# A decoder layer on eight cores: the first stage's token blocks as 258, 258 and 512 columns in place of 512, 258 and 258

**Trace summary.** The page is one execution under the profiler, slowest core; times in us unless marked ns, Lnnn a source line. Parts: engine busy times, 40 slices in busy tenths (PEclk is TensorE's granted clock), DMA queues, the critical chain, the costliest instruction groups (busy, mean ns, idle before and its releaser), DMA issues.

```text
span 1300.0 us, 20183 instructions; the slowest of 8 cores (1295.6 to 1300.0 us)
## 1 busy us (share of the span) xinstructions
PE 1237.4 (95%) x7540; PEld 683.7 (53%) x7678; DVE 695.6 (54%) x1353; ACT 567.1 (44%) x1088; POOL 108.9 (8%) x148
## 2 busy tenths in 40 slices
PE   2989999999999998999999999999999999999997
PEld 1544655667666645666644444455444444444443
DVE  2674244778423566666754334577433475556534
ACT  2764357655222246544532337665212264444112
POOL 6251000000000000000000000000000000000000
PEclk9979999999999999999999999999999999999999
DMA  9995405585978274433457652532825573324602
GB/s 164 181 207 89 66 3 73 91 132 75 165 173 131 48 147 71 93 55 68 75 140 153 145 97 40 91 65 39 189 40 91 101 125 63 69 33 80 99 16 114
DMA packets 35158, 126.65 MB, mean 97 GB/s; under 512 B 2804, under 2 KB 3060, under 8 KB 35064
## 3 DMA queue, kind: packets, MB, share of 16 engines
q0 software_dynamic: 28144, 101.61, 47.3%
q1 hardware_dynamic: 6920, 23.73, 5.4%
HBM read 214.34 MB, written 8.39 MB: 171 GB/s over the span
## 4 chain that ended last, share of the span: by engine, by line
PE 86%; DVE 4%; DMA 4%; ACT 3%; issue 2%; POOL 1%; ACTq 0%; DVEq 0%; POOLq 0%
PE psum L558 49%; PE psum L886 12%; PE psum L806 8%; PE psum L707 4%; PE psum L857 4%; DMA arena<-xin 2%; PE psum L580 2%; DMA wslot<-w_ada 1%; PE psum L541 1%; PE psum L674 1%; DVE arena L1446 1%; PE psum L747 1%; PE psum L748 1%; PE psum L522 1%; ACT sqj L1078 0%
## 5 line engine op out<-in xcount | busy, mean ns | idle before, releaser
L558 PE MATMUL psum<-arena,wslot 128*128 128x512 bf16 (+1 forms) x3919 | 710.1, 336 | 11.6 <-ACT arena L981 4.1
L558 PEld LDWEIGHTS psum<-arena,wslot 128*128 128x128 bf16 x4000 | 387.3, 98 | 304.4 <-issue 13.7
L1007 ACT ACTIVATE arena<-psum,pcol_t 128x512 bf16<-128x512 f32 (+2 forms) x180 | 105.5, 599 | 223.3 <-PE psum L558 221.7
L886 PE MATMUL psum<-wslot,arena 128*128 128x512 bf16 x688 | 151.7, 379 | 2.2 <-ACT arena L981 1.4
L806 PE MATMUL psum<-arena,wslot 128*128 128x512 bf16 (+1 forms) x630 | 115.4, 336 | 0.5
L964 ACT ACTIVATE sqj<-arena 128x1024 bf16<-128x1024 f32 (+3 forms) x50 | 52.6, 1053 | 138.1 <-DVE arena L1689 99.7
L886 PEld LDWEIGHTS psum<-wslot,arena 128*128 128x128 bf16 x704 | 68.7, 98 | 83.8 <-issue 1.7
L1158 ACT ACTIVATE arena<-arena 128x1028 f32<-128x1028 f32 (+3 forms) x48 | 47.4, 987 | 117.4 <-DVE arena L1656 117.4
L806 PEld LDWEIGHTS psum<-arena,wslot 128*128 128x128 bf16 x640 | 62.4, 97 | 48.7
L1654 DVE SCALAR_TENSOR_TENSOR arena<-arena,pcol_t 128x1028 f32<-128x1028 f32 (+3 forms) x48 | 57.5, 1198 | 41.8 <-ACT arena L1157 41.8
L1007 ACT ACTIVATE arena<-psum 128x512 f32<-128x512 f32 (+1 forms) x110 | 53.6, 506 | 25.3 <-PE psum L558 25.3
(11 more groups left out here) (203 smaller groups left out, 1182.3 us busy)
## 6 DMA issues: line engine op xcount, KB each, us to landing
wslot<-w_in POOLq DMA_DIRECT2D x32, 1024.0 KB, 12.9
wslot<-w_ada POOLq DMA_DIRECT2D x12, 1024.0 KB, 13.9
wslot<-w_up_a POOLq DMA_DIRECT2D x10, 1024.0 KB, 10.7
wslot<-w_up_g POOLq DMA_DIRECT2D x10, 1024.0 KB, 14.0
arena<-xin SPq DMA_DIRECT2D x16, 512.0 KB, 16.1
wslot<-w_down POOLq DMA_DIRECT2D x8, 1024.0 KB, 10.3
y<-arena SPq DMA_DIRECT2D x16, 512.0 KB, 2.8
xt<-xin SPq DMA_DIRECT2D x10, 512.0 KB, 3.9
```

The source lines that it names most:

```text
L558: ins = pe.matmul(psum[:, b, 0:n], lhsT=w[:, k, col0:col0 + 128], rhs=K.hT[:, k, t0:t0 + n], start=(k == 0), stop=(k == 7))
L886: ins = pe.matmul(psum[:, b, :], lhsT=K.act[jj][:, t0:t0 + 128], rhs=w[:, jj % 8, :], start=(jj == 0), stop=(jj == NFF - 1))
L1007: act.activation(out=out[:, t0:t0 + n], in_=psum[:, P.of(name + (i,)), 0:n], func=func, **kw)._wait_ge(*T.at("psum", *name, i)).then_inc(* ...
```

**Old kernel.**

- time, median of 3 runs: 1302.2 us (lowest 1301.73)
- profiled execution: time, span: 1301.02 us, 1300.0 us (slowest of 8 cores)
- PE busy: 1237.4 us, 95%
- DVE, ACT, POOL busy: 695.6, 567.1, 108.9 us
- chain that ended last: PE 86%, DVE 4%, DMA 4%, ACT 3%, issue 2%
- all matmuls of the token blocks in line 558: x3919, 710.1 us busy, 11.6 us idle before them
- matmuls of the token blocks in line 806: x630, 115.4 us busy, 0.5 us idle before them

**Computes.**

```python
def mixer(h, ...):
    proj = h @ w_in + b_in
    xin, bg, cg, q, k, v, o, ig, fg, gate_c, gate_m = jnp.split(proj, ...)
    p_conv = (bg * causal_dwconv(cg * xin, conv_mix_w)) @ w_proj_conv
    hm = sigmoid(o) * rmsnorm(mlstm_chunkwise(q, k, v, ig, fg), mlstm_head_g)
    z = sigmoid(gate_c) * p_conv + sigmoid(gate_m) * (hm @ w_proj_mlstm)
    return z @ w_out

def conv_ffn(h, w_up, conv_ffn_w, w_down):
    a, gt = jnp.split(h @ w_up, 2, axis=-1)
    return (silu(causal_dwconv(a, conv_ffn_w)) * gt) @ w_down

h = rmsnorm(x, g_norm_mix) * (1 + sc1) + sh1
x = x + gt1 * mixer(h, ...)
h = rmsnorm(x, g_norm_ffn) * (1 + sc2) + sh2
x = x + gt2 * conv_ffn(h, ...)
return rmsnorm(x, g_final)
```

**Modification.** The first stage's 1028 columns are cut at other places. The number of blocks, of matmuls and of columns stays; what changes is which of the three blocks is the long one, and so what "first block" means in the two lists above, which token groups a block touches, and the times from which `mix_orders` makes its order. The second stage's blocks (512 and 512) are left as they are.

```diff
-TBS = [[(C0 - HAL, 512), (C0 - HAL + 512, 258), (C0 - HAL + 770, 258)], [(C0, 512), (C0 + 512, 512)]]
+TBS = [[(C0 - HAL, 258), (C0 - HAL + 258, 258), (C0 - HAL + 516, 512)], [(C0, 512), (C0 + 512, 512)]]
```

**After the run.** Run time went up by 0.51%.

| | before | after |
|---|---|---|
| time, median | 1301.97 us | 1307.38 us |
| ratio after to before, 95% interval | | 1.0051 [1.0039, 1.0062], so 5.1 to 8.1 us more |
| span of the cores, profiled execution | 1295.6 to 1300.0 us | 1302.8 to 1306.2 us |

The medians are of six runs each; three of these twelve were disturbed, with times of 1461 us and more, and are left out of the ratio.

A forecast was written before the change was run, and what follows sets the result against it. The prediction took TensorE, busy 95% of the span, to bound the kernel. It summed 1302.2 + 1.7 (prefix passes) + 0.2 (up projections) and a little for the mixing part to about 1304.5 us, range 1300 to 1309.

The forecast's parts named there:

- the three terms: Forecast losses in the first stage: +1.7 us between the prefix passes, +0.2 at the up projections, a little for the mixing part.
- The gap between the prefix passes: Before pass 1: two first blocks of k give 1.74 us less filler, pass 1 can't start earlier; about +1.7 us.
- The start of the up projections: TensorE's wait for line 981: ScalarE free about 3.3 us earlier, filler 3.5 us shorter, wait stays about 2 us; +0.2.
- when ScalarE comes free: At the up projections: chains of 2.7 us instead of 3.9 and a shorter first block free ScalarE about 3.3 us earlier.
- few waits exist there: Mixing part: order shifts by less than a block, last block's eviction grows, but few waits exist; 0 to +2 us allowed.
- Merge, output and down projection: Merge, output projection and down projection were said to have slack at their seams; no term in the sum.
- The late loads: Strongest way to a clearly slower time: weight slots freed later, several loads landing behind TensorE's need, up to 1330 us.

**Why it became slower, and where the prediction held.**

The forecast was 1304.5 us (1300 to 1309), 2.3 us more than before, from lost filler: work that TensorE does while it would otherwise wait. The kernel went from 1301.97 to 1307.38 us, a ratio of 1.0051 [1.0039, 1.0062]. The direction and the kind of cause were right, two of the three terms were too small. That the time lies inside the range is partly luck: the range was wide enough, but the loss is more than twice the one forecast, and its largest part, in the mixing part, stood in the sum with 0.4 us.

**Main cause.** TensorE's work is the same; what grew is its waiting. This kernel runs the first block of a unit ahead of several waits, as work to cover them. A first block of 258 columns in place of 512 covers about 0.85 us less (1.69 us for two), and the columns taken from it come later, where there is no wait to cover. What ends the wait comes no earlier between the prefix passes, 0.2 us earlier in the mixing part, and 1.9 us earlier at the up projections, where four first blocks cover some 3.4 us less. This was undone or done alone in three places of the first stage: between the two prefix passes it costs 1.7 us, at the start of the up projections 1.1 us at an unchanged clock, and in the mixing part the cut of the convolution's units, made alone, costs 2.8 us. The mixing part lost 3.4 us in all; with its old order put back it still lost 2.6 us, so the new order, which the widths also set, accounts for the other 0.8. The sum of the three stretches is 6.2 us; the ratio says 5.1 to 8.1 us.

**The gap between the prefix passes: right, +1.7 us.** The forecast was that pass 1 cannot start earlier, since VectorE's emptying of an accumulator releases it, and that two first blocks of k lose 2 x 0.87 us. From the gates to the state the cores took 27.54 us before and 29.23 us after, 1.69 us more on every core, and the wait ahead of pass 1 grew from 0.5 to 2.2 us. From pass 0 to the gates, with that wait in it, both kernels took 40.5 to 40.6 us: pass 1 came no earlier, and the columns taken from the two blocks of k ran behind the gates. In the kernel after, the granted clock was 1.00 from 100 us to the end of this stretch on every core. With the blocks of k alone cut as before, both were back (27.54 and 0.5 us).

**The start of the up projections: the step that failed is when ScalarE comes free.** TensorE waits there for line 981, which ScalarE reaches behind two chains of eviction, taps and SiLU. I had ScalarE free 3.3 us earlier, against 3.5 us less filler: 2 x 1.2 us for the shorter chains, and 0.87 us since the first block would be there sooner. The chains did get shorter, but they did not start sooner. Here are VectorE and ScalarE of the kernel before (core 2; start, length, engine, line, operation, and in brackets the idle time before it and what ended it):

```profile
493.84 0.16 DVE L1645 COPY arena<-ahalo 128x2 f32<-128x2 f32 x1
494.21 0.23 DVE L1649 TENSOR_SCALAR arena<-arena,pcol_t 128x4 f32<-128x4 f32 x1 [0.21 <-ACT arena L1007]
...
498.03 0.23 DVE L1649 TENSOR_SCALAR arena<-arena,pcol_t 128x4 f32<-128x4 f32 x1 [1.18 <-ACT arena L1007]
...
495.22 1.28 ACT L1158 ACT_TABLE_LOAD   x1
496.81 0.63 ACT L1158 ACTIVATE arena<-arena 128x512 f32<-128x512 f32 x1 [0.31 <-DVE arena L1656]
```

and of the kernel after (core 6):

```profile
494.23 1.90 DVE L1289 TENSOR_SCALAR arena<-psum,G,modc 128x256 bf16<-128x256 f32 x4
496.04 0.16 DVE L1645 COPY arena<-ahalo 128x2 f32<-128x2 f32 x1
496.38 0.23 DVE L1649 TENSOR_SCALAR arena<-arena,pcol_t 128x4 f32<-128x4 f32 x1 [0.18 <-DVE arena L1645]
...
497.71 0.49 DVE L1656 SCALAR_TENSOR_TENSOR arena<-arena,pcol_t 128x258 f32<-128x258 f32 x1
...
499.26 0.23 DVE L1649 TENSOR_SCALAR arena<-arena,pcol_t 128x4 f32<-128x4 f32 x1 [0.98 <-ACT arena L1007]
...
495.12 0.40 ACT L1007 ACTIVATE arena<-psum 128x258 f32<-128x258 f32 x1
496.64 0.51 ACT L1157 ACTIVATE arena<-arena,pcol_t 128x258 f32<-128x258 f32 x1 [1.12 <-DVE arena L1649]
497.17 1.28 ACT L1158 ACT_TABLE_LOAD   x1
498.46 0.42 ACT L1158 ACTIVATE arena<-arena 128x258 f32<-128x258 f32 x1
```

Line 1649 is the first step of VectorE in the chain. Before, ScalarE's eviction of the block ended its wait; after, VectorE's own order does: it is still emptying transposed tokens (line 1289) while the block, evicted at 495.5, lies ready. Counted from VectorE's last eviction of the output projection (line 1636, 488.88 before, 491.07 after), line 1649 starts after 5.3 us in both. From there to the line on which TensorE waits, line 981, the chains take 501.25 - 494.21 = 7.0 us before and 501.53 - 496.38 = 5.2 us after. So ScalarE comes free 1.9 us earlier, not 3.3: the start that did not come sooner takes 0.9 of the difference, and the chains, which got 0.95 us shorter each and not 1.2 (line 1649 to the next, 3.82 to 2.88 us; from there to line 981, 3.22 to 2.27), take the other 0.5. Against some 3.4 us less filler TensorE's wait grows from 1.8 to 3.2 us.

In the first chain ScalarE's table also counts. Its load of 1.28 us used to end before the taps did (line 1158 waited 0.31 us more for VectorE); with short taps, which end at 498.20 (line 1656), line 1158 follows the load at once, at 498.46, so the load adds 0.2 to 0.3 us. The Trainium skill, page "ScalarE: Activation LUTs", section "What ACT_TABLE_LOAD costs", gives 1283 ns for the load, as the trace shows, and about 1380 ns of drain beside it, 2.66 us for a switch; here the load starts 0.02 us behind the activation ahead of it (line 1157, until 497.15) and the next activation begins right when it ends, so no such drain shows in this chain.

With the up projections' blocks alone cut as before, the wait was 1.8 us again, and the stretch up to the down projection went from 160.2 to 159.1 us at an unchanged clock, from 161.5 to 161.8 down to 160.6 to 160.8 us where the clock fell once. With the change the stretch grew 1.1 us while the wait grew 1.5. The starts of the matmuls (each less the one before it and less the time of the earlier one's columns, columns/2400 us) on two cores whose clock stayed granted in full, core 0 before and core 5 after, show where 0.4 us came back: the kernel before stood still for another 0.24 and 0.21 us right behind the wait, the kernel after did not.

**The mixing part: the step that failed is "few waits exist there".** For that reason I allowed 0 to 2 us; it took 3.4 us, 177.3 to 180.7. The list of waits shows what is left of slack at the end, not how much filler stands ahead of each wait. The wait at 271 us tells how. TensorE in the kernel before (core 2; a line of several matmuls bears the shape of its first):

```profile
263.11 1.89 PE L522 MATMUL psum<-wslot,scolbc 128*128 128x512 bf16 x8
264.83 1.89 PE L558 MATMUL psum<-arena,wslot 128*128 128x512 bf16 x7
...
267.89 2.77 PE L558 MATMUL psum<-arena,wslot 128*128 128x258 bf16 x16
271.84 2.35 PE L558 MATMUL psum<-arena,wslot 128*128 128x258 bf16 x17 [1.19 <-ACT arena L1007]
```

and in the kernel before with only the convolution's units x, c and b cut anew (core 1, lines 5 higher):

```profile
264.22 1.89 PE L527 MATMUL psum<-wslot,scolbc 128*128 128x512 bf16 x8
265.95 1.04 PE L563 MATMUL psum<-arena,wslot 128*128 128x258 bf16 x8
...
268.15 2.77 PE L563 MATMUL psum<-arena,wslot 128*128 128x512 bf16 x16
272.75 1.47 PE L563 MATMUL psum<-arena,wslot 128*128 128x258 bf16 x10 [1.83 <-ACT arena L1012]
```

From the broadcast matmul (line 522, here 527) to the release of the wait it is 271.84 - 263.11 = 8.7 us before and 272.75 - 264.22 = 8.5 us with the new cut: the release hardly moves. What TensorE does meanwhile is that broadcast, a whole unit of x, two short steps of the mLSTM and the first block of a unit of b: up to the start of the wait (267.89 + 2.77 and 268.15 + 2.77) it takes 7.55 us before and 6.70 us with the new cut, 0.85 us less, which is the shorter first block of b. The wait grows by 0.64 us. The release is 0.2 us earlier since ScalarE's eviction of the shorter first block of x ends it. Otherwise ScalarE frees the bank late since it stands behind the squares of an mLSTM chunk, and those behind VectorE's taps; none of this depends on the first block of b.

The other extra waits of that run, on lines 772 and 726, are of the same kind but for one. Here is the first place, before (core 1):

```profile
257.18 1.89 PE L558 MATMUL psum<-arena,wslot 128*128 128x512 bf16 x8
258.91 0.39 PE L772 MATMUL psum<-identb,xnb 128*128 128x128 bf16 x4
...
257.89 0.81 ACT L1007 ACTIVATE arena<-psum,pcol_t 128x258 f32<-128x258 f32 x2
```

and with x, c and b cut anew (core 1):

```profile
258.63 1.04 PE L563 MATMUL psum<-arena,wslot 128*128 128x258 bf16 x8
259.94 0.38 PE L777 MATMUL psum<-identb,xnb 128*128 128x128 bf16 x4 [0.26 <-ACT arena L1012]
260.51 0.38 PE L731 MATMUL psum<-identb,arena 128*128 128x128 bf16 x4 [0.19 <-ACT arena L1012]
...
259.34 1.03 ACT L1012 ACTIVATE arena<-psum,pcol_t 128x258 f32<-128x258 f32 x2
```

ScalarE starts the evictions that end these waits 0.71 us behind the first block's start in both. A first block of 512 columns outlasts the first eviction; one of 258 does not. The starts of the matmuls, taken as above on core 1 of both kernels, account for the whole 2.8 us: gaps of over 0.15 us rise from six with 4.0 us to ten with 6.6 us, all smaller ones from 7.4 to 7.6 us. Behind short first blocks lie 0.77 us more at 260 us, 0.65 us at the wait above and 0.99 us at 315 us, 2.4 us together. The long last block is the smaller part. At 312 us it gives 0.27 us: VectorE's eviction of the last block of c takes 0.75 us in place of 0.49, and the mLSTM's steps behind it start that much later. In the second wait at 260 and at 315 us ScalarE's eviction of the last block of x, 0.2 us longer, counts as well. One gap of before, 0.25 us, is gone.

Before the runs I held the new order of the mixing part to be the cause. It is a part: made alone, it cost 2.0 us (177.3 to 179.35), but with the new cut in place, putting the old order back returned only 0.8 us (180.7 to 179.9). Cut and order overlap. With the new order on ScalarE and VectorE alone it was 0.85 us; how the rest comes about is open. An example of what the order does: in the kernel after, VectorE's step for the first chunk (line 1506) comes behind evictions that it preceded before (lines 1476 and 1498), ScalarE's squares with their table loads follow later, and line 747 waits 1.4 us for line 1491.

**Merge, output and down projection** had slack at their seams, as forecast: the output projection took 35.28 us in both kernels, and the merge's spread, 114.7 to 118.6 against 114.9 to 119.2 us, comes from waits for loads in both. The late loads that I had named as the way to a much slower time did not come: TensorE's waits for w_ada on line 514 add to 21.1 us on core 2 before and 20.6 us on core 6 after.

**What to carry to other kernels.**

Where a list of work puts "the first block" of a unit ahead of a wait, that block's width is a parameter of the schedule: before changing it, look up at each such place what ends the wait and whether the block feeds it, and count the filler that goes. A chain that gets shorter gains only from the point at which its engine gets to it: look at what that engine does before, and at what its waits were hiding (here a table load). When an order is computed from sizes, a change of sizes is two changes, and they are best measured apart.

**What the runs showed of the hardware.**

The granted clock of TensorE fell to half, 1.2 GHz, at the start of the up projections, on some cores and not on others, with the same waits ahead of it. In stretches of the kernel before (start:end, us, busy times of PE, PEld, DVE, ACT, POOL, then PEclk, DMA share and GB/s), core 2 and then core 5, each from 1.2 us behind the end of its second wait:

```profile
502.90:506.30 3.40, 3.40 (x32) 3.00 (x32) 1.84 (x4) 1.32 (x4) 0.00 (x0) 1.00 0.00 0
```

```profile
497.60:501.00 3.40, 3.40 (x17) 2.44 (x17) 1.82 (x4) 1.13 (x3) 0.00 (x0) 0.50 0.26 52
```

Both had waited 1.8 us twice, 11 us apart, the second time until 1.2 us before. Before the change six cores fell so once and two not; after it five fell once, two over a longer stretch, and one not:

```profile
500.80:507.60 6.80, 5.20 (x17) 2.64 (x19) 2.76 (x9) 3.63 (x8) 0.00 (x0) 0.50 0.71 116
```

That is core 6 after; its wait for line 981 reaches into the stretch. A fall cost 1.4 to 1.7 us of the stretch (159.1 against 160.5 to 160.8 us before), the longer one 2.6 to 2.7 us (160.2 against 162.8 to 162.9 after). The Trainium skill, page "TensorE: Matmul & The Clock Gate", Part 1, has the gate go by how busy the engine has lately been; the trace agrees in that the falls come at a place with waits, but why equal waits make one core fall and another not is open. For reading such profiles it means that cores are to be compared at the same clock before a microsecond is put down to a change. An example is the stretch of k and q, which the change took from 27.54 to 29.23 us at full clock. One core each of two other runs took 29.23 us with the blocks of k as before, since its granted clock was 0.50 for a part of it (on core 6 of the kernel before with the new order of the mixing part, from 127.7 to 131.1 us). The same number has two causes, and only the granted clock tells them apart.
